# A recurrence's first gates moved into the attention's steps, in an encoder layer on eight cores

## The edit

The eight gate groups of head 0 (`hf`, `hb`) become projection groups of attention steps 4 to 7, evicted by VectorE as plain copies; ScalarE takes their sigmoids at the end of step 8, and logs and exponentials at the ends of steps 9 to 15; the cumulative sums and keys are put into VectorE's steps 9 to 15. Head 0 takes its halves in another order. Two value groups (`hv`, 1) move from head 0 of the recurrence into step 16. The bias tables of ScalarE go to steps 1, 3, 4, 6, 8 and 10. At the start, x tiles from the fifth on, and the value weights, wait until the query/key weights have landed. Buffers are laid out anew so that the attention's and the recurrence's don't overlap in those steps.

```diff
+        late_groups = [([late[2 * n]], [late[2 * n + 1]]) for n in range(4)]
+        late_groups += [([later[2 * n], gates0[2 * n]], [later[2 * n + 1], gates0[2 * n + 1]]) for n in range(4)]
+        late_groups += [([later[2 * n]], [later[2 * n + 1]]) for n in range(4, 8)]
+        late_groups += [([values[2 * n]], [values[2 * n + 1]]) for n in range(4)] + [(values[8:10], [])]
...
+        FIRST = [(1, 1), (1, 0), (0, 0), (0, 1)]
...
-        hg_late_v = {("beta", 0): (0, 1), ("alpha", 1): (2, 3), ("beta", 1): (4, 5), ("alpha", 2): (6, 7)}
+        hg_late_v = {("alpha", 1): (2, 3), ("beta", 1): (4, 5), ("alpha", 2): (6, 7)}
...
             for i in range(NT):                                     # SyncE: x tiles
                 sp.wait_ge(v_x0, i - NX + 1)
+                if i == 4:
+                    sp.wait_ge(d_wqk[0], 32)
                 sp.dma(xs[i % NX], x_d[i * 128:(i + 1) * 128, :], d_x0[i % NX])
...
+            pool.wait_ge(d_wqk[0], 32)
             pool.dma(wnv.rearrange("p c n -> p (c n)"), w_nv_d, d_wnv)
...
-            for x in hg_first[3:]:                                  # TensorE, after the last step
-                hg_proj(x[1], x[2], x[3])
-            pe.wait_ge(v_yna, 16)
-            pe.wait_ge(v_nae, 32)
+            pe.wait_ge(v_nae, NLATE)
             hg_T(0, 0)
...
+            def hg_sigmoids():                                      # ScalarE
+                act.wait_ge(v_lb, 1)
+                act.go(e.activation(out=lbv, in_=lbv, func=AF.Sigmoid), a_lb)
+                act.wait_ge(v_nae, max(na_group(*g) for g in gates0) + 1 - NEARLY)
+                for d in (1, 0):
+                    copy(sF[d], sF[d], a_sg, func=AF.Sigmoid)
...
-                if n in (0, 1, 4, 5, 8, 9):
-                    na_table(2 + n // 4 * 2 + n % 4)
+                if n in (1, 3, 4, 6, 8, 10):
+                    na_table({1: 2, 3: 3, 4: 4, 6: 5, 8: 6, 10: 7}[n])
+                if n == 8:
+                    hg_sigmoids()
+                elif n == 9:
+                    for qr in (2, 3, 0, 1):
+                        hg_G(0, 1, qr)
+                elif n == 10:
+                    hg_X(0, 1, 1)
+                    hg_E(0, 1, 1)
...
+                elif n == 15:
+                    hg_E(0, 0, 1)
...
+                if kind in ("hf", "hb"):                            # VectorE
+                    dve.go(e.tensor_copy(out=Q(sF[kind == "hb"], x), in_=bk), v_nae)
...
+                elif n == 9:
+                    hg_scan(0, 1, 1)
+                elif n == 10:
+                    hg_scan(0, 1, 0)
+                    hg_kt(0, 1, 1)
+                elif n == 11:
+                    hg_kt(0, 1, 0)
+                elif n == 12:
+                    hg_scan(0, 0, 0)
+                elif n == 13:
+                    hg_scan(0, 0, 1)
+                elif n == 15:
+                    hg_kt(0, 0, 1)
```

More of the change, by code:

```diff
@@ L207, in build_program @@
         y_memT = A.at(RB + 32 * KB, [128, 4, T], BF16)
[L209 to L225, removed]
+        qT = [A.at(RC + o * KB, [128, T], BF16) for o in (0, 72)]
+        kT = [A.at(RC + o * KB, [128, T], BF16) for o in (4, 76)]
+        wqk = [[A.at(RC + (o + 4 * i) * KB, [128, 8, 256], BF16) for i in range(2)] for o in (16, 8)]
+        wnv = A.at(RC + 24 * KB, [128, 8, 512], BF16)
+        vaug = A.at(RC + 80 * KB, [128, 16, 512], BF16)
+        vone = A.at(RC + 106 * KB, [128, 64], BF16)
+        nraw = A.at(RC + 96 * KB, [128, NTR * 112], F32)
+        x0p = [A.at(RC + (40 + 2 * k) * KB, [128, 8, 128], BF16) for k in range(4)]
+        rowgb, rowone = A.at(RC + 48 * KB, [1, 2, D], F32), A.at(RC + 32 * KB, [1, 128], F32)
+        nb = Bump(A, RB + 16 * KB, RB + 48 * KB)
+        Pt = [[nb.alloc([128, 2, 15 * QW[k]], BF16) for k in range(4)] for _ in range(3)]
+        EB = [A.at(RC + 56 * KB, [128, 2, NTR, 112], BF16), nb.alloc([128, 2, NTR, 112], BF16)]
         nh = Bump(A, cb.top, 12 * KB)
@@ L312, in build_program @@
         p_sc, a_pT, v_P, p_blk, p_av = (sem(n) for n in ("p_sc", "a_pT", "v_P", "p_blk", "p_av"))
-        a_lnD, a_rcn, v_yna, v_x0p = (sem(n) for n in ("a_lnD", "a_rcn", "v_yna", "v_x0p"))
+        a_lnD, a_rcn, v_yna, v_x0p, a_sg = (sem(n) for n in ("a_lnD", "a_rcn", "v_yna", "v_x0p", "a_sg"))
         d_whs, d_whv = [sem(f"d_whs{i}") for i in range(4)], sem("d_whv")
@@ L356, in build_program @@
         late = [("q", 3, 0), ("k", 3, 0), ("v", 3, 0), ("v", 3, 1), ("v", 3, 2), ("v", 3, 3), ("q", 3, 1), ("k", 3, 1)]
-        late += [(kd, tb, x) for x in (2, 3) for tb in range(4) for kd in "qk"]
+        later = [(kd, tb, x) for x in (2, 3) for tb in range(4) for kd in "qk"]
+        gates0 = [("hf", 0, n) for n in range(4)] + [("hb", 0, n) for n in (2, 3, 0, 1)]
+        values = [("hv", 0, x) for x in range(8)] + [("hv", 1, 0), ("hv", 1, 1)]
+        late_groups = [([late[2 * n]], [late[2 * n + 1]]) for n in range(4)]
+        late_groups += [([later[2 * n], gates0[2 * n]], [later[2 * n + 1], gates0[2 * n + 1]]) for n in range(4)]
+        late_groups += [([later[2 * n]], [later[2 * n + 1]]) for n in range(4, 8)]
+        late_groups += [([values[2 * n]], [values[2 * n + 1]]) for n in range(4)] + [(values[8:10], [])]
+        late = [g for a, b in late_groups for g in a + b]
         na_order = [("q", 0, 0), ("k", 0, 0), ("q", 0, 1), ("k", 0, 1)] + [x[1:] for x in start_order if x[0] == "p"]
         NEARLY = len(na_order)
-        late += [("hv", 0, x) for x in range(8)]
+        NLATE = len(late)
         na_order += late
@@ L393, in av_count @@
             return m if not na_parts(m)[1] else 0
-        def step_groups(n):
-            return late[2 * n:2 * n + 2]
         def four(kind, h):
@@ L403, in build_program @@
         HALVES = [(0, 0), (1, 1), (1, 0), (0, 1)]
+        FIRST = [(1, 1), (1, 0), (0, 0), (0, 1)]
         def half_no(h, d, j):
-            return 4 * h + HALVES.index((d, j)) + 1
+            return 4 * h + (HALVES if h else FIRST).index((d, j)) + 1
         def half_done(kind, h, j):
             return max(hg_index(kind, h, 2 * j), hg_index(kind, h, 2 * j + 1)) + 1
-        hg_late_v = {("beta", 0): (0, 1), ("alpha", 1): (2, 3), ("beta", 1): (4, 5), ("alpha", 2): (6, 7)}
+        hg_late_v = {("alpha", 1): (2, 3), ("beta", 1): (4, 5), ("alpha", 2): (6, 7)}
         def hg_alpha(h):
@@ L438, in hg_beta @@
             return four(HGO, h) + [("p", "v", 1, n) for n in hg_late_v.get(("beta", h), ())]
-        hg_first = four(HGF, 0) + [("p", HGB, 0, n) for n in (2, 3, 0, 1)]
-        hg_groups = hg_first + [x for h in range(4) for x in hg_alpha(h) + hg_beta(h) if x[0] == "p"]
+        hg_groups = [x for h in range(4) for x in hg_alpha(h) + hg_beta(h) if x[0] == "p"]
         hg_place = {x[1:]: k for k, x in enumerate(hg_groups)}
@@ L575, in pool_program @@
             pool.dma(wqk[0][1].rearrange("p c n -> p (c n)"), w_qk_d[0, 1], d_wqk[0])
+            pool.go(e.memset(scanm, 1.0), g_scm)
+            pool.wait_ge(g_scm, 1)
+            pool.go(e.memset(scanm.rearrange("p (c s) -> p c s", c=16)[:, :, 0:1], 0.0), g_scm)
+            pool.wait_ge(d_wqk[0], 32)
             pool.dma(wnv.rearrange("p c n -> p (c n)"), w_nv_d, d_wnv)
@@ L581, in pool_program @@
             pool.wait_ge(p_naw, na_group("v", 3, 3) + 1)
-            pool.dma(whv.rearrange("p c n -> p (c n)"), w_hgv_d, d_whv)
-            pool.wait_ge(p_sc, 48)
             for kind in (HGF, HGB, HGQ, HGO):
                 pool.dma(whs[kind].rearrange("p c n -> p (c n)"), w_hgs_d[0, kind], d_whs[kind])
+            pool.wait_ge(p_naw, na_group("k", 3, 1) + 1)
+            pool.dma(whv.rearrange("p c n -> p (c n)"), w_hgv_d, d_whv)
             def load_w(kind, h):
-                pool.wait_ge(p_hgw, hg_index(kind, h - 1, 3) + 1)
+                if h == 1 and kind in (HGF, HGB):
+                    pool.wait_ge(p_naw, max(na_group("hf" if kind == HGF else "hb", 0, n) for n in range(4)) + 1)
+                else:
+                    pool.wait_ge(p_hgw, hg_index(kind, h - 1, 3) + 1)
                 pool.dma(whs[kind].rearrange("p c n -> p (c n)"), w_hgs_d[h, kind], d_whs[kind])
@@ L599, in hg_eT @@
                                       in_=src[:, 16 * t:16 * t + 16, :]), g_eT)
+            load_w(HGF, 1)
+            load_w(HGB, 1)
+            for d, j in FIRST:
+                hg_eT(0, d, j)
             pool.wait_ge(v_yna, 16)
[L602 to L606, removed]
             for h in range(4):
                 if h == 0:
-                    load_w(HGF, 1)
-                if h < 3:
+                    pass
+                elif h < 3:
                     load_w(HGB, h + 1)
@@ L627, in pool_program @@
                                                 op=ALU.mult), g_S)
-                    if k == 0:
+                    if k == 0 and h >= 1:
                         hg_eT(h, 1, 0)
@@ L712, in na_proj @@
                     pe.wait_ge(v_x0p, 4 * tb + x + 1)
```

(129 more changed lines are left out.)

## The program it belongs to

```python
x = layer_norm(x, ln_emb_g, ln_emb_b)                       # (8, 2048, 1024)
proj = x @ w_in[0]
na_q, na_k, na_v, hg_q, hg_i, hg_og, hg_ff, hg_fb, mem_q, gates = jnp.split(proj, _split_points(), axis=-1)
y_na = neighbourhood_attention(na_q, na_k, na_v, na_rpb[0]) # 8 heads of 64, 8 x 16 window on a 32 x 64 grid
y_hg = hgrn2_bidirectional(hg_q, hg_i, hg_og, hg_ff, hg_fb, lb_all[0, 0], lb_all[1, 0], hg_norm_g[0])
y_mem = memory_attention(mem_q, mem, w_mem_kv[0])           # then three gated branches, w_out, LN, FF, LN

def gates(fpre, lb):                                        # per direction, 4 heads of 128
    f = lb + (1.0 - lb) * jax.nn.sigmoid(fpre)
    k = (1.0 - lb) * jax.nn.sigmoid(-fpre)
    return k, jnp.log(f)
# in chunks of 64: b = cumsum(log f); the scan uses q * exp(b), k * exp(-b), and a state per chunk
```

## Baseline

| what | before |
|---|---|
| median of three runs | 1284.39 us (1282.24 to 1286.5) |
| the profiled execution | 1288.26 us, its slowest core's span 1287.2 us |
| TensorE, VectorE, ScalarE, GpSimd busy | 92%, 62%, 42%, 17% |
| chain that ended last | TensorE 77%, ScalarE 9%, VectorE 8%, DMA 4% |

### Profiler output for the unedited kernel

The page is one execution under the profiler, slowest core; times in us unless marked ns, Lnnn a source line. Parts: engine busy times, 40 slices in busy tenths (PEclk is TensorE's granted clock), DMA queues, the critical chain, the costliest instruction groups (busy, mean ns, idle before and its releaser), DMA issues.

```text
span 1287.2 us, 18035 instructions; the slowest of 8 cores (1273.1 to 1287.2 us)
## 1 busy us (share of the span) xinstructions
PE 1185.0 (92%) x7168; PEld 581.5 (45%) x7168; DVE 803.6 (62%) x1307; ACT 534.7 (42%) x935; POOL 215.4 (17%) x215
## 2 busy tenths in 40 slices
PE   4788995698897898999999999999999999999997
PEld 3444472354544454444444444444444444444443
DVE  6875662787788625344444449986365746553688
ACT  2477865475858347322222226751312020213232
POOL 0000000424251401244444440000000000000000
PEclk9899997789998998999999999999999999999999
DMA  9625210110203405733333329034422223210122
GB/s 223 181 81 151 80 35 1 17 26 9 34 1 62 119 1 95 192 70 71 70 70 70 70 99 243 2 58 74 66 33 33 34 45 54 33 33 1 49 99 114
DMA packets 43511, 90.12 MB, mean 70 GB/s; under 512 B 2722, under 2 KB 25634, under 8 KB 41764
## 3 DMA queue, kind: packets, MB, share of 16 engines
q0 software_dynamic: 30768, 39.85, 19.8%
q1 hardware_dynamic: 12660, 49.14, 10.9%
HBM read 115.71 MB, written 13.11 MB: 100 GB/s over the span
## 4 chain that ended last, share of the span: by engine, by line
PE 77%; ACT 9%; DVE 8%; DMA 4%; issue 2%; SPq 0%; DVEq 0%; POOL 0%; ACTq 0%
PE pp L1091 17%; PE pp L1102 16%; PE pp L1052 13%; PE pp L1057 6%; PE pp L841 6%; ACT big L1112 4%; PE pp L741 4%; PE pp L1074 3%; PE pp L838 2%; ACT big L1232 2%; PE pp L795 2%; DVE big L1551 2%; DVE big L1412 2%; DMA big<-nab 1%; DVE big L1572 1%
## 5 line engine op out<-in xcount | busy, mean ns | idle before, releaser
L1112 ACT ACTIVATE big<-pp 128x512 f32<-128x512 f32 (+6 forms) x486 | 321.8, 684 | 630.0 <-PE pp L1091 264.9
L1412 DVE TENSOR_TENSOR big<-pp,big 128x512 f32<-128x512 f32 (+2 forms) x480 | 319.4, 672 | 322.6 <-PE pp L1057 133.9
L1091 PE MATMUL pp<-big 128*128 128x512 bf16 x1024 | 224.0, 379 | 0.3 <-ACT big L1112 0.3
L1102 PE MATMUL pp<-big 128*128 128x512 bf16 x1024 | 222.5, 379 | 0.0
L1052 PE MATMUL pp<-big 128*128 128x512 bf16 x768 | 183.5, 382 | 1.2 <-ACT big L1112 1.2
L1102 PEld LDWEIGHTS pp<-big 128*128 128x128 bf16 x1024 | 100.2, 98 | 120.8
L1091 PEld LDWEIGHTS pp<-big 128*128 128x128 bf16 x1024 | 99.7, 98 | 118.4 <-ACT big L1112 0.5
L841 PE MATMUL pp<-big 128*128 128x512 bf16 x512 | 127.8, 402 | 10.6 <-ACT big L1112 10.6
L1052 PEld LDWEIGHTS pp<-big 128*128 128x128 bf16 x768 | 75.5, 98 | 93.1 <-issue 4.9
L1057 PE MATMUL pp<-big 128*128 128x512 bf16 x384 | 99.1, 381 | 0.0
L625 POOL TENSOR_TENSOR big<-big 128x512 bf16<-128x512 f32 (+1 forms) x64 | 71.1, 1134 | 70.0 <-DVE big L1572 69.9
(11 more groups left out here) (118 smaller groups left out, 1099.6 us busy)
## 6 DMA issues: line engine op xcount, KB each, us to landing
big<-x SPq DMA_DIRECT2D x32, 512.0 KB, 6.6
big<-w_ff POOLq DMA_DIRECT2D x16, 1024.0 KB, 8.6
y<-big SPq DMA_DIRECT2D x25, 512.0 KB, 2.6
big<-nab SPq DMA_DIRECT2D x8, 1232.0 KB, 5.9
big<-w_mg POOLq DMA_DIRECT2D x8, 768.0 KB, 7.3
big<-y SPq DMA_DIRECT2D x9, 512.0 KB, 15.6
big<-w_hgs POOLq DMA_DIRECT2D x16, 256.0 KB, 4.0
big<-lnp SPq DMA_DIRECT2D x6, 512.0 KB, 7.1
```

What stands on the lines that cost most here:

```text
L1091: pe.go(e.matmul(out=bk, lhsT=w1[g % 2][:, kc, fb * 128:(fb + 1) * 128], rhs=x1T[:, kc, tb * 512:(tb + 1) * 512], start=(kc == 0), stop=(k ...
L1102: pe.go(e.matmul(out=bk, lhsT=hT[g_ % 3][:, fb, i * 128:(i + 1) * 128], rhs=w2[g_ % 3][:, fb, hf * 512:(hf + 1) * 512], start=(g_ == g and ...
L1112: act.go(e.activation(out=out, in_=in_, func=func, scale=scale), s)
L1412: dve.go(e.tensor_tensor(out=out, in0=in0, in1=in1, op=op), s)
```

## A guess before measuring

TensorE was taken to set the pace in the attention, then to idle during the first head's serial gate chain. Terms: 20 - 6 - 2 + 3 = 15 us gained, giving 1269 us, range 1259 to 1279.

## Timing with the edit

New time over old: 0.9896, so faster.

| | before | after |
|---|---|---|
| median time | 1284.49 us (1282.24 to 1286.5, 4 runs) | 1271.99 us (1271.69 to 1272.55, 4 runs) |
| ratio, 95% interval | | 0.9896 [0.9874, 0.9919] |
| profiled execution, its slowest core | 1288.26 us, 1287.2 us | 1271.69 us, 1270.7 us |
| median of the eight cores' spans, profiled execution | 1277.0 us | 1266.2 us |

The kernel became 12.5 us faster; 1269 us had been forecast. In the profiled executions the median core gained 10.8 us.

The account below looks back on a forecast made before the run.

Parts of the forecast that it names:

- The passage would shrink from 35.7 to 3 us: Attention's last product to second key transposes: 3 us remain of 35.7, eight gate groups cost 15 us in steps 4 to 7; gain 17.5 us.
- Groups behind the passage would run at full clock again: Projection groups right after the passage, below full clock before (first took 3.6 us against 1.9), gain 2 to 3 us.
- A ScalarE block of 9 us at the end of step 8: Bias table, two 2048-column sigmoids, two function-table loads: TensorE runs dry about 4 us, then some 2 us of lower clock.
- ScalarE's free time would just hold the logs and exponentials of steps 9 to 15: Steps 9 to 15: ScalarE takes eight logs (5.75 us) and eight exponentials (8 us), which its free time just holds.
- Moving two value groups forward would lose 2 us: Two value groups that filled waits of the first head come earlier: 2 us lost.
- The start would gain 3 us: TensorE's 9.1 us start wait for query/key weights: held-back x tiles land them sooner, but VectorE's normalization paces; 3 us counted.
- The rival that was given 0.05: ScalarE 2 to 3 us behind in every step 8 to 15, late x tiles starve normalization: near 1290 us; slower, chance 0.05.

## Afterwards

### Why the prediction was right, and which of its terms were off

The forecast was 1269 us (1259 to 1279), faster with a chance of 0.9; measured were 1271.99 us. The main cause is shown: the first head's gates used to run through sigmoid, log, cumulative sum, exponential and keys while TensorE had nothing to do, and this chain now runs beside the attention. The passage from the attention's last product to the second transposes fell from 34.9 to 2.9 us (medians of the cores), and with the chain alone put back behind the attention the kernel took 1286.95 us, ratio 1.0009 [0.9989, 1.0029] to the kernel before, so all of the gain is gone without it. A second cause has nothing to do with the gates: with only the respaced bias tables and the reordered start the kernel before came to 0.9956 [0.9924, 0.9988], 5.7 us.

Point by point:

- The passage would shrink from 35.7 to 3 us while eight groups go into TensorE's full steps for 15 us: a gain of 17.5 us. Right. Measured are 32.0 us gained, and 3.4 to 3.5 us for two groups in each of four steps, 13.9 us, so 18.1 us.
- Groups behind the passage would run at full clock again, 2 to 3 us. Mis-sized. The first full projection there still ran near half speed (3.15 us for 7 matmuls, 3.60 us for 8 before), as short waits remain. From the second transposes to the next head's first ones the cores' median fell from 53.7 to 52.1 us, and that stretch holds two groups fewer as well. To the end of the kernel it is 1.3 us, no more than this stretch differs between kernels that share its code (1046.1, 1047.0 and 1047.3 us).
- A ScalarE block of 9 us at the end of step 8 would starve TensorE for 4 us and cost 2 us of clock. The mechanism is right: the block is 8.7 us, the wait 5.3 us, the next projection 3.60 us instead of 1.90, and step 9 grew from 5.6 to 13.8 us, 8.2 us where 6 were counted. With the chain put back it fell to 5.6; with the two sigmoids cut to a few columns it fell to 9.5.
- ScalarE's free time would just hold the logs and exponentials of steps 9 to 15. Nearly right: it is busy 19.81 of 20 us from 180 us on, and steps 10 to 16 are 1.8 us longer with the chain than without it, most of that (1.3 us) in step 11.
- Moving two value groups forward would lose 2 us. It lost nothing that the milestones show, for a reason that was not counted. In the kernel before, only five of the eight gate groups stand behind the attention; three stand in its last step, ahead of the last product (5.35 us of TensorE), and the description of the kernel before is wrong there. The value groups took their place (3.67 us), and the last product then waits 1.38 us for VectorE: from step 15's first score to the end of that product 12.94 us passed before and 12.96 us now.
- The start would gain 3 us: 2.1 us.
- Two terms are missing from the sum, and this is the step that failed: the bias tables were counted as neither gain nor loss. Spread out, they saved 6.3 us (3.5 us in steps 0 to 3, and 1.4 us each in steps 6 and 10, where two tables followed each other). But the change also issues the recurrence's weight loads, five of them, right ahead of the fifth table's load. That took 13.8 us, ScalarE waited 8 us on it, and step 5 lost 7.3 us. With the weights that aren't needed yet held behind that table the wait was gone, step 5 fell from 16.4 to 9.1 us, and the kernel took 1265.8 us, ratio 0.9854 [0.9818, 0.9891].

The sum of what the milestones show: -18.1 (passage and groups) - 1.3 (the rest) + 8.2 (step 9) - 2.1 (start) - 6.3 (tables) + 7.3 (late table) = -12.3 us, and 1.5 us more lost in steps 11 to 16, which makes the 10.8 us of the median core. The timed slowest core gained 12.5 us. The two missing terms cancelled to a microsecond; that the total lay closer than its parts was luck.

The rival that was given 0.05, that ScalarE falls behind in every step from 8 to 15 and eats the gain, came true in step 9 (8.2 us) and, more weakly, in step 11 (1.3 us), not in the others.

### What to carry to other kernels

A serial chain over several engines in front of the busiest one is worth taking apart whole: moved in part (projections early, the chain still behind) it gained nothing here (ratio 1.0009). When work is put on an engine that is half idle, count the longest single piece that it makes between two things the busy engine waits for, not the sum. When a weight load is issued earlier, look up which other load, on whatever queue, is wanted in the same microseconds, and let the one that is wanted later wait for it.

### What the runs showed of the hardware

A table load of 1.2 MB on SyncE's queue took 13.8 us (13.0 to 14.6 on the eight cores) while weight loads issued by GpSimd were under way, and 5.2 to 5.7 us when those were held back; the next table's load, which then ran beside them, took 11.6 to 15.1 us instead. The Trainium skill, in "DMA: Bandwidth & Descriptors", section "Queues, rings and completion order", says that each DMA engine takes turns between the queues that have work, packet by packet; the trace agrees as far as a load beside others more than doubled.

After a wait of 5.3 us TensorE's next projection ran at half speed (3.60 us against 1.90), and after one of 1.9 us still slowly (2.65 us). The granted clock was 1.00 (2.4 GHz) in the 4.4 us ahead of the longer wait and 0.50 (1.2 GHz) while that projection ran; behind the shorter wait its mean was 0.69, between the two levels. In the 22 us around the longer wait it was 0.84, and in the next 20 us 1.00. So a short wait for ScalarE was paid a second time here.
